# Modulation vectors summed on VectorE instead of TensorE, with their loads placed between those of the input projection

## The edit

The matmuls of the sums go away. For each half vector VectorE runs eight steps, one per tile: the tile of 128x512 times silu(c) (one value per partition) plus the running sum, in place in `parts`. Each step signals a semaphore that the next one waits for, and VectorE gives the two slots of the ring back. The matmuls against ones stay, now against the full `ones`, and read 128 partial rows. Every third pair of slots in the input projection's loads stays with w_in, and the two between them bring a half vector each: vectors 2, 3, 4, 5 of this layer, then 0 and 1 of the next. The constants and x are loaded ahead of the first vectors. The transposes of x for the input projection move from the head of a layer to before the loop and to the end of the layer.

```diff
-INPUT_AT = (0, 1, 2, 3, 4, 5)
-GATES_AT = (6, 9, 13, 17)
-BRANCH_AT, WO_AT, SHARED_AT = 18, 20, 26
-ADA_AT = (None, None, (7, 8), (10, 11), (12, 14), (15, 16))
-NEXT_AT = 22
+INPUT_AT = (0, 3, 6, 9, 12, 15)
+VECTORS = (2, 3, 4, 5, 0, 1)
+VECTOR_AT = ((1, 2), (4, 5), (7, 8), (10, 11), (13, 14), (16, 17))
+GATES_AT = (18, 19, 20, 21)
+BRANCH_AT, WO_AT, SHARED_AT = 22, 24, 26
...
 @ SyncE
+            sp.dma_start(cst[:, :], consts).then_inc(const_in, 16)
+            sp.dma_start(xs[:, :, :], x[0].rearrange("(t p) d -> p t d", p=P)).then_inc(x_in, 16)
             for h in range(4):
                 slot = slot_of(h - AHEAD)
                 for i in range(2):
                     load(slot + i, 0, ada[0][:, 4 * i:4 * i + 4, h * 512:h * 512 + 512], 4)
-            sp.dma_start(cst[:, :], consts).then_inc(const_in, 16)
-            sp.dma_start(xs[:, :, :], x[0].rearrange("(t p) d -> p t d", p=P)).then_inc(x_in, 16)
...
                 for i, col in enumerate((2 * BW, FF_COL + NH + 2 * BW, FF_COL + NH, FF_COL + NH + BW, 0, BW)):
                     columns(INPUT_AT[i], win[l], col)
+                    of = l if VECTORS[i] > 1 else (l + 1) % DEPTH
+                    for half in range(2):
+                        columns(VECTOR_AT[i][half], ada[of], VECTORS[i] * D + half * 512)
+                for g in range(4):
+                    columns(GATES_AT[g], win[l], FF_COL + NH + 3 * BW + BW * g)
...
 @ TensorE
-            def vector_sums(n, bank):
-                w = static_view(n, KT)
-                for t in range(KT):
-                    q = t % 4
-                    m = mm(ps[bank][32 * q:32 * q + 32, :], csrep[:, t, :], w[:, t, :], t < 4, t >= 4, tile_position=(0, 32 * q))
...
+            def vector_reduced(v, bank=6):
                 if v in GATES:
+                    for half in range(2):
+                        m = mm(ps[bank + half][:, :], ones, parts[v % 2][:, half * 512:half * 512 + 512])
                 else:
                     for t in range(KT):
+                        m = mm(ps[bank + (v in (1, 4))][:, t:t + 1], parts[v % 2][:, t:D:KT], ones[:, 0:1])
                 m.then_inc(red_ready, 1)
...
+                def summed(k):
+                    pe.wait_ge(sum_step, sum_steps(l, k + 1))
+                    pe.wait_ge(red_used, reductions(l, k - (VECTORS[k] in (1, 4))))
+                    vector_reduced(VECTORS[k])
...
                 for i in range(6):
...
+                    if i < 3:
+                        summed(i)
                     if i == 3:
                         forget_logits()
                     if i == 4:
                         forget_sums()
+                        summed(3)
+                summed(4)
...
+                summed(5)
+                pe.wait_ge(red_used, reductions(l + 1))
...
                 for h in range(2 * NH + 2):
...
-                    if h < len(ADA_STEPS):
-                        vector_step(h)
...
-                transpose_x(1, 0)
-                for h in range(4):
-                    landed(NEXT_AT + h)
-                    vector_sums(NEXT_AT + h, 2 + h)
-                pe.wait_ge(parts_act, l * 4 + 8)
+                transpose_x(1, 0, l * 4 + 3)
...
 @ VectorE
+            def half_summed(v, half, n, gens, steps, fresh):
+                a = parts[v % 2][:, half * 512:half * 512 + 512]
+                w = static_view(n, KT)
+                for t in range(KT):
+                    slot = slot_of(n) + t // 4
+                    if t % 4 == 0:
+                        dve.wait_ge(ring_full[slot], (gens[t // 4] + 1) * 16)
+                    if fresh and t == 0:
+                        V.tensor_scalar(a, w[:, t, :], csT[:, t:t + 1], None, ALU.mult).then_inc(sum_step, 1)
+                    else:
+                        V.scalar_tensor_tensor(a, w[:, t, :], csT[:, t:t + 1], a, ALU.mult, ALU.add).then_inc(sum_step, 1)
+                    dve.wait_ge(sum_step, steps + t + 1)
+                    if t % 4 == 3:
+                        dve.sem_inc(ring_free[slot], 1)
...
                 modulate(0)
+                vector(0)
+                vector(1)
+                vector_used(0)
+                vector(2)
                 for a in range(2):
+                    if a:
+                        vector_used(1)
+                        vector(3)
+                        vector_used(2)
                     for tt in range(TT):
                         # rotary embedding of column block 2 + a
...
                 V.tensor_tensor(nlogf[:, :, :], zneg[:, :, :], softp[:, :, :], ALU.add).then_inc(nlogf_ready, 1)
+                vector(4)
+                vector_used(3)
+                vector(5)
...
+                vector_used(4)
+                vector_used(5)
```

More of the change, by code:

```diff
@@ L47, with reductions, sum_steps @@
 STATIC_AT = -2 * STATIC_LOADS % SLOTS
-INPUT_AT = (0, 1, 2, 3, 4, 5)
-GATES_AT = (6, 9, 13, 17)
-BRANCH_AT, WO_AT, SHARED_AT = 18, 20, 26
-ADA_AT = (None, None, (7, 8), (10, 11), (12, 14), (15, 16))
-NEXT_AT = 22
-GATES = (2, 5)
[L58 to L72, removed]
+INPUT_AT = (0, 3, 6, 9, 12, 15)
[3 more added lines that the diff above has]
+BRANCH_AT, WO_AT, SHARED_AT = 22, 24, 26
+GATES = (2, 5)
+SUM_STEPS = 2 * len(VECTORS) * KT
+def reductions(l, k=0):
+    return 2 + l * len(VECTORS) + k
+def sum_steps(l, k, half=0):
+    return 4 * KT + l * SUM_STEPS + (2 * k + half) * KT
 ALPHA = float((2 * DEPTH) ** 0.25)
@@ L208, in decoder @@
         csT = sb("csT", [P, KT])
-        csrep = sb("csrep", [P, KT, 32])
         modc = sb("modc", [P, 4, KT])
@@ L310, in decoder @@
         out_done = sem("out_done")
-        cs_ready, csrep_ready = sem("cs_ready"), sem("csrep_ready")
-        zero_parts, ada_ready, parts_act, parts_dve = sem("zero_parts"), sem("ada_ready"), sem("parts_act"), sem("parts_dve")
+        cs_ready = sem("cs_ready")
+        zero_parts, sum_step = sem("zero_parts"), sem("sum_step")
         red_ready, red_used = sem("red_ready"), sem("red_used")
@@ L408, in pair @@
                         load(slot, expert_gen(slot, q, l, rnd), ex_d[l, o, 2 * q + e], 2)
-                def vector_half(v, half):
-                    columns(ADA_AT[v][half], ada[l], v * D + half * 512)
                 for i, col in enumerate((2 * BW, FF_COL + NH + 2 * BW, FF_COL + NH, FF_COL + NH + BW, 0, BW)):
                     columns(INPUT_AT[i], win[l], col)
[L416 to L420, removed]
+                    of = l if VECTORS[i] > 1 else (l + 1) % DEPTH
[3 more added lines that the diff above has]
+                    columns(GATES_AT[g], win[l], FF_COL + NH + 3 * BW + BW * g)
                 for i, w in enumerate(wbr):
@@ L424, in _ @@
                     columns(WO_AT + half, wo[l], half * 512)
-                for h in range(4):
-                    columns(NEXT_AT + h, ada[(l + 1) % DEPTH], h * 512)
                 slot = slot_of(SHARED_AT)
@@ L472, in _ @@
                 for v in range(2, 6):
[L473 to L476, removed]
+                    pool.wait_ge(red_ready, reductions(l, max(v - 3, 0)))
                     apart(pool)
@@ L501, in _ @@
                 pe.sem_inc(ring_free[i], 1)
-            pe.wait_ge(csrep_ready, 1)
             freed = []
@@ L525, in vector_reduced @@
-            def vector_reduced(v, half, bank):
+            def vector_reduced(v, bank=6):
                 if v in GATES:
-                    m = mm(ps[bank][:, :], quad, parts[v % 2][:, half * 512:half * 512 + 512])
+                    for half in range(2):
+                        m = mm(ps[bank + half][:, :], ones, parts[v % 2][:, half * 512:half * 512 + 512])
                 else:
                     for t in range(KT):
-                        m = mm(ps[bank][:, t:t + 1], parts[v % 2][:, t:D:KT], quad[:, 0:1])
+                        m = mm(ps[bank + (v in (1, 4))][:, t:t + 1], parts[v % 2][:, t:D:KT], ones[:, 0:1])
@@ L532, in vector_reduced, with transpose_x @@
                 m.then_inc(red_ready, 1)
-            def next_reduced(v):
+            def transpose_x(which, tt, ready):
+                pe.wait_ge(x_ready, ready)
                 for t in range(KT):
-                    m = mm(ps[7][:, v * KT + t:v * KT + t + 1], parts[v][:, t:D:KT], quad[:, 0:1])
-                    if freed and t < KT - 1:
+                    m = nc.tensor.transpose(ps[x_bank(which, tt) + t // 4][:, t % 4 * P:t % 4 * P + P], xs[:, tt, t:D:KT], ident)
+                    if t % 4 == 3:
+                        m.then_inc(xt_ready, 1)
+                    elif freed:
@@ L539, in next_reduced @@
                         free(m)
[L540 to L545, removed]
             pe.wait_ge(const_in, 16)
+            for tt in range(TT):
+                transpose_x(0, tt, tt + 1)
             for v in (0, 1):
-                pe.wait_ge(parts_act, 2 * v + 2)
-                next_reduced(v)
-            pe.wait_ge(red_used, 1)
+                pe.wait_ge(sum_step, 2 * KT * (v + 1))
+                vector_reduced(v, 0)
@@ L560, in landed @@
```

(62 more changed lines are left out.)

## What the kernel has to compute

```python
def reference(x, c, w_ada, b_ada, w_in, ...):
    cs = jax.nn.silu(c)                              # one vector of 1024
    for l in range(DEPTH):
        mod = cs @ w_ada[l] + b_ada[l]
        sh1, sc1, g1, sh2, sc2, g2 = [m[:, None, :] for m in jnp.split(mod, 6, axis=-1)]
        u = x * (1.0 + sc1) + sh1
        y = token_mixer(u, w_in[l], ...)             # input projection, two attentions of 8 heads, gates, w_br, w_o
        x = layer_norm(DN_ALPHA * x + (1.0 + g1) * y, ln_g[l, 0], ln_b[l, 0])
        u = (x * (1.0 + sc2) + sh2).reshape(B * S, D)
        y = moe(u, ...)                              # shared expert and 64 routed experts
        x = layer_norm(DN_ALPHA * x + (1.0 + g2) * y, ln_g[l, 1], ln_b[l, 1])
    return x
```

## Baseline

| | before |
|---|---|
| time, median of 3 (range) | 1808.83 us (1805.49 to 1812.89) |
| span of the profiled execution | 1806.3 us |
| mean granted TensorE clock | 0.975 of full speed |
| TensorE matmul busy | 1727.2 us, 96% |
| VectorE busy | 558.0 us, 31% |
| ScalarE busy | 466.5 us, 26% |
| moved by DMA | 535.22 MB, 296 GB/s over the span |
| share of TensorE in the chain that ended last | 93% |

### One profiled run, no edit

How to read it: one execution, slowest core, us unless ns; L and a number is a source line. 1 busy time by engine, 2 the same in 40 slices (tenths; PEclk the granted TensorE clock), 3 DMA queues, 4 the chain that set the end, 5 groups by cost and what they waited for, 6 DMA issues and landing times.

```text
span 1806.3 us, 28175 instructions
## 1 busy us (share of the span) xinstructions
PE 1727.2 (96%) x10622; PEld 971.9 (54%) x10688; DVE 558.0 (31%) x1254; ACT 466.5 (26%) x1037; POOL 45.3 (3%) x49
## 2 busy tenths in 40 slices
PE   5999999999999999999979999998999999999995
PEld 3476775745445544544535777665445445544542
DVE  0013333423333233333232133234333333333335
ACT  2012230222323323233220222121323323223232
POOL 2000000200000000000010000011000000000000
PEclk8999899899999999999989999999999999999998
DMA  9834563779999999999773258364999999999990
GB/s 341 317 117 152 222 233 128 308 280 381 371 379 378 371 380 371 377 370 376 283 253 140 94 186 318 120 271 194 374 380 375 374 372 383 371 373 378 376 362 24
DMA packets 116104, 535.22 MB, mean 296 GB/s; under 512 B 8928, under 2 KB 8976, under 8 KB 66128
## 3 DMA queue, kind: packets, MB, share of 16 engines
q1 hardware_dynamic: 114096, 529.54, 75.9%
q0 software_dynamic: 1952, 4.93, 0.9%
HBM read 533.39 MB, written 1.05 MB: 296 GB/s over the span
## 4 chain that ended last, share of the span: by engine, by line
PE 93%; DVE 3%; issue 1%; DMA 1%; ACT 1%; SPq 1%; DVEq 0%; PEldq 0%; ACTq 0%
PE ps L498 91%; DMA cst<-in_constants 1%; PE ps L866 1%; PE ps L693 1%; SPq L381 1%; DVE mid L1268 0%; PE ps L868 0%; PE ps L566 0%; DVE wide L1190 0%; ACT mid L913 0%; DVE wide L1178 0%; ACT wide L913 0%; PE ps L893 0%; DVE wide L1176 0%; DVE bst L1180 0%
## 5 line engine op out<-in xcount | busy, mean ns | idle before, releaser
L498 PE MATMUL ps<-ring,mid 128*64 128x512 f32 (+1 forms) x2208 | 524.1, 596 | 8.5 <-DVE mid L1293 4.7
L498 PEld LDWEIGHTS ps<-ring,mid 128*64 128x64 f32 (+1 forms) x2208 | 176.7, 141 | 333.5 <-issue 331.8
L498 PEld LDWEIGHTS ps<-mid,wide 128*128 128x128 bf16 x3168 | 211.8, 147 | 71.5 <-issue 51.9
L498 PE MATMUL ps<-ring,small 128*64 128x512 f32 x1024 | 233.8, 598 | 0.0
L498 PE MATMUL ps<-mid,wide 128*128 128x128 bf16 x3168 | 220.4, 226 | 5.7 <-DVE mid L1284 5.7
L498 PE MATMUL ps<-uT,ring 128*128 128x256 f32 (+1 forms) x1024 | 214.9, 369 | 0.5 <-ACT wide L913 0.5
L498 PEld LDWEIGHTS ps<-uT,ring 128*128 128x128 f32 x1024 | 181.2, 200 | 29.3 <-issue 8.1
L498 PE MATMUL ps<-wide,small 128*128 128x512 bf16 x726 | 178.4, 378 | 6.9 <-ACT wide L913 3.1
L913 ACT ACTIVATE wide<-ps,wslot 128x512 bf16<-128x512 f32 x128 | 87.9, 687 | 290.5 <-PE ps L498 290.5
L913 ACT ACTIVATE small<-ps 128x256 f32<-128x256 f32 (+2 forms) x160 | 64.8, 405 | 355.4 <-PE ps L498 293.9
L1320 DVE SCALAR_TENSOR_TENSOR wide<-ps,wslot,wide 128x512 f32<-128x512 f32 x128 | 96.1, 750 | 142.3 <-ACT wide L913 142.3
(11 more groups left out here) (144 smaller groups left out, 956.3 us busy)
## 6 DMA issues: line engine op xcount, KB each, us to landing
ring<-in_w_exp_gate SPq DMA_DIRECT2D x128, 1024.0 KB, 8.7
ring<-in_w_exp_up SPq DMA_DIRECT2D x128, 1024.0 KB, 10.7
ring<-in_w_exp_down SPq DMA_DIRECT2D x128, 1024.0 KB, 8.2
ring<-in_w_ada SPq DMA_DIRECT2D x56, 1024.0 KB, 8.0
ring<-in_w_in SPq DMA_DIRECT2D x40, 1024.0 KB, 13.8
ring<-in_w_o SPq DMA_DIRECT2D x8, 1024.0 KB, 13.2
ring<-in_w_br_fox SPq DMA_DIRECT2D x4, 1024.0 KB, 14.9
ring<-in_w_br_dil SPq DMA_DIRECT2D x4, 1024.0 KB, 6.7
```

Of the source, the lines that this page charges most:

```text
L498: return nc.tensor.matmul(dst, lhsT, rhs, start=start, stop=stop, **kw)
```

## Expected

TensorE was taken to set the end in the input projection and attention. Minus 49 for sums and waits, plus 6 for the start, plus 4 for stalls made minus 39 us, so 1770 us; range 1755 to 1794 us.

## On the chip

Change in run time: +0.39%.

The changed kernel takes 1819.51 us (median of 8 runs, 1811.97 to 1822.14), the kernel before, run beside it, 1811.58 us. The ratio is 1.0039 with a 95% interval of 1.0023 to 1.0055: 0.4% slower, where 2% faster was forecast.

A forecast was written before the change was run, and what follows sets the result against it.

The forecast's parts named there:

- minus 49 for the removed sums: In the two layers: 24 sums of half vectors, 48 us, nearly all on the path, plus 1 us of waits on copies.
- plus 6 for the start: Before the first layer: projection starts at 47 us, not 43.5, on an idled TensorE with some microseconds at lower clock.
- plus 4 for stalls in the projection stage: Input projection: loads, VectorE and TensorE nearly balanced, so 2 us a layer allowed for stalls.
- TensorE as the bound in attention: Attention: TensorE runs without a gap in a stretch, clock near full, so its matmuls on the vectors are on the path.
- the price of a VectorE step: Start and input projection: about 0.75 us a step, 32 steps at the start and 96 a layer, 72 us.
- The slower way that I named: Projection and start: 1.1 us steps free the ring late; projection grows some 25 us a layer, giving 1825 us; slower 0.05.
- its own 9: Start, if a chained VectorE step costs 1.1 us: the start grows by 9 us.
- VectorE ready at 38 us: Start: 32 VectorE steps of about 0.75 us, 24 us from about 14 us on, end at 38 us.
- The low clock that I had counted in the 6 us: Start of the projection: TensorE has idled, so some microseconds at a lower clock, within the plus 6.

## Looking back

### Why the prediction was wrong

The forecast was 1770 us, from minus 49 for the removed sums, plus 6 for the start, plus 4 for stalls in the projection stage. The changed kernel took 1819.5 us, 0.4% more than the 1811.6 of the kernel before. The main cause is that the stage of the input projection became 27.4 us longer beyond the reductions moved into it (the matmuls against ones, which sum a vector's partial rows over the partitions), mostly since TensorE ran there at half clock, while the removed sums gave back only 24.6 us and the start and the turn of the loop took 11.5 us.

The stages are compared in one profiled execution of each kernel, with the reductions that only moved taken out. "Projection" is the input projection, "attention" what follows it up to the output projection, "shared stage" the shared expert with the routing, and "turn" the step of the loop from the first layer to the second.

| us | forecast | measured |
|---|---|---|
| sums and their waits gone | -49 | -24.6 |
| start, and the turn to the second layer | +6 | +8.0 and +3.5 |
| projection stage, both layers | +4 | +27.4 |

They sum to +14.3 us, where the spans of the two executions differ by 13.5 us (the moved reductions take some 0.4 us a layer less than the old ones), and the medians of all executions by 7.9. Two steps failed, by 24.4 and 23.4 us; either of them right would have left the kernel faster.

**Right: TensorE as the bound in attention, and the price of a VectorE step.** Attention lost 13.2 and 10.4 us once 15.4 us of sums a layer were gone from it. A VectorE step took 0.752 us and 0.79 us from start to start. The slower way that I named, steps of 1.1 us and 1825 us in all, did not happen, and the ring did not starve the projection: nearly all blocks began without a wait. The terms given for that way add up to 1825 us only with the 6 us of the start on top of its own 9, and to 1819 us without them; that this lies near the measured time is chance.

**The step that made the kernel slower: "I allow 2 us a layer for stalls" in the projection.** I had checked whether loads and VectorE keep pace, and had taken it that the moved reductions cost no more than their own time. In fact the stage grew by 27.4 us over two layers, most of it TensorE at half clock. A column reduction is eight matmuls against one column. While TensorE worked on it, counted as busy all the time, the granted clock fell from 1.00 to 0.50, and the block behind took 16.81 instead of 13.90 us. Four blocks behind such reductions, and the transposes behind another one in each layer, make up 14.1 us of the 27.4. With 64 columns instead of one, the same 3.8 us of reduction in the first layer left the clock at 1.00 and the blocks at 13.95 us, and the kernel took 10.9 us less, 1808.6 us. That is the part shown by a run of its own; the loads and VectorE were unchanged in it, so contention for memory is not what slowed those blocks. It does not cure every place: in the second layer one block behind 64 columns took 15.34 us. The Trainium skill, "TensorE: Matmul & The Clock Gate", section "What's actually happening", says that the default is a throttled state which activity releases and that the clock follows how busy TensorE has been. The two levels agree with the trace (1.00 and 0.50). That the clock follows how busy the engine was does not show in the busy time of the profile: TensorE was counted 4.00 of 4.00 us busy when the clock was at 0.83, and again when it was at 0.50.

**Waits cost more than their length.** TensorE waited 0.96 us in the first layer and 3.00 us in the second for the first vector's sums, since VectorE could begin only when GpSimd had cleared the buffer and loaded the bias, at 55.4 us, with TensorE in its projection since 51.5 us. The 3.00 us wait was followed by half clock and 3.2 us more. With VectorE's steps in the layers on half of the columns, which leaves out half of the sums, the kernel took 13.9 us less, 1805.6 us. The price behind a wait did not grow with its length: behind waits of 3.1 to 8.1 us in the variants of the changed kernel it was 1.6 to 1.8 us, and behind waits of 0.7 to 1.0 us it was 0.1 us.

**The first term, minus 49, was twice too large.** I took 24 sums at 2.0 us as lying on the path, as TensorE was busy nearly all the time around them. In the layers they took 45 us in all, as four in a row took 7.1 us. Eight of them, 14 us, stood in the shared expert's stage. There they ran while ScalarE modulated x and ahead of routing on VectorE; without them TensorE waited for the modulated x (2.55 and 1.59 us), the products behind ran at half clock, and the chain then ran over the routing. With half of all sums left out of the kernel before it took 14.3 us less, where 20.5 us of matmuls were gone, and that stage became no shorter. After the change, without both the 7.1 us of sums and the 7.7 us of reductions, that stage is 8 us shorter, so the sums in it were worth about half a microsecond a layer. The chain of waits of the changed kernel shows who sets the end there:

```profile
342.46 1.50 ACT uT L844 x4
343.96 1.80 ACT wide L844
345.78 1.28 ACT L844
...
347.38 2.68 DVE mid L1170
```

In the kernel before TensorE has the chain in that place:

```profile
329.56 19.63 PE ps L498 x112
```

It is on TensorE from 329.56 to 349.2 us, and only the last 10 us of the routing are in it; the rest lay hidden behind the reductions and the shared expert's products. In the changed kernel some 20 us of it are in the chain.

**The start: direction right, size short by 5.5 us.** I had VectorE ready at 38 us; it was at 42.6, as it waited for pieces of the first vectors that now land behind the constants (3.0 and 2.4 us), and one column reduction (3.98 us) can only follow. The low clock that I had counted in the 6 us came on top: the first block of each layer took 16.2 and 16.6 us, about 2.5 us more than before, and the table has that under the projection. The turn to the second layer, 3.5 us, I had not seen at all: the transposes of x end the layer, and behind them comes the turn of the loop before the projection can start, where before the turn was over when x arrived. With the old order of loads and transposes the kernel took 6.4 us less, 1813.1 us, and began its projection at 42.35 instead of 51.45 us.

**What stays open.** The 64 columns, the half width and the old start together take 23.1 us off (1796.4 us), less than the 31.2 us of the three alone. And the 64 columns (32 for one pair of vectors) gained nothing in the kernel before (1811.8 against 1811.1 us): low clock left two places there and came in two others. Behind which matmuls the clock drops in a given execution is not settled. In the kernel before with half of the sums left out, one column reduction at 183 us was followed by matmuls at full clock. That the late bias load alone makes the first wait is read from the trace; an earlier bias load was not tried.

### What to carry to other kernels

Work taken off the busiest engine is worth only what the chain loses in that stage: see what ran beside it and would end last instead. A stage in which TensorE is busy all the time may still end by another chain. One-column matmuls among large ones are worth a look at the granted clock behind them; where it falls, try more columns, which cost next to nothing here (3.79 against 3.73 us) and gained 11 us in one kernel and nothing in the other. And price a wait of TensorE with the half clock behind it: 1.6 to 3.2 us more for waits of 3 to 8 us in this case.

### What the runs showed of the hardware that was not expected

- TensorE's clock fell while the engine was counted as fully busy: in the changed kernel eight one-column matmuls ran from 84.1 to 87.9 us, and the granted clock was 1.00 up to 86 us, 0.50 from 87 to 93 us and 1.00 again from 94 us. With 64 columns each it stayed at 1.00 in the same place. Neither holds everywhere: one such one-column group was followed by full clock, and three 64-column groups, one with 64 columns alone and two with the three edits together, by blocks of 15.3 to 15.7 us.
- Behind the forget gate's matmuls of 8 columns the clock fell in some places and not in others: the block behind them took 14.06 us in one layer of the kernel before and 15.75 us in the other, and 16.82 us in the kernel before with its column reductions against 64 columns.
- A weight load of a column reduction, which reads every eighth column of its fp32 tile, took 333 ns on average, and the loads of the wide reductions, which read neighbouring columns of the ones, 190 ns in the median. With one moving column or 64 the loads took the same, 333 and 334 ns, and so did the reduction, 3.73 and 3.79 us.
